# A hybrid attention/RWKV layer with a mixture of experts: the end of the expert stage rewritten, with an early scatter, the residual in PSUM and column-wise down weights

## The chip, the cores and the metric

The kernel runs on one core of one Trainium2 chip. The metric is the device time of one execution in microseconds. The core has TensorE (PE) for matrix products, VectorE (DVE), ScalarE (ACT), GpSimd (POOL) and SyncE (SP), which here issues the transfers from HBM.

## The reference

One decoder layer for 256 tokens of 2048 features in fp32: RMSNorm, one input projection, differential attention beside RWKV-7 time mixing, an output projection and a residual add; then a mixture of 32 SwiGLU experts, and a final RMSNorm. What matters here is the last part:

```python
grp = jnp.argmax(lg, axis=-1)                        # one of 4 groups
top_p, top_i = lax.top_k(jax.nn.softmax(le), 2)      # two of its 8 experts
hdn = jax.nn.silu(xblk @ w_gate[e]) * (xblk @ w_up[e])   # 2048 -> 512
yb = (hdn @ w_down[e]) * row_gate                    # 512 -> 2048
h = h + out.at[row_tok].add(yb)
return h * rsqrt(mean(h * h) + eps) * g_final
```

Each expert's three matrices are 4 MB each, so the expert stage reads 96 chunks of 4 MB, 403 MB in all.

## The kernel before

The first part of the kernel (projections, attention, RWKV, router) is not touched. It leaves the residual in `res`, 128 partitions by two token tiles `t` by 2048 features, and tables of the tokens that each expert got, in `pick` and `pickg` (the latter with the gates).

The expert stage goes over 32 experts, `n` = 0 to 31, in eight batches of four (`i` the batch, `u` the expert in it). Each expert has room for B = 32 tokens; an expert with more would get a further unit in a loop behind a run-time branch (`units > 0`), which is not entered in the profiled execution. The weights pass through a ring of four slots of 4 MB (`ring`, `mslot`), in the order gate, up, down. SyncE issues the load of a chunk as soon as the slot's former content has been read (`m_read`), so three to four chunks are always in flight. The chunk's arrival is counted in `m_ring`.

The order of the work is written out by hand, engine by engine, with semaphores between them; each engine runs its instructions in that order. For one expert TensorE does, in `expert`:

- `gate_up(.., 1)`, the up products: 16 products of 512 columns, four side by side in column strips of 32, with the tokens as stationary operand and the weights moving. An fp32 product is two instructions in the trace, so they are 32 there;
- `gather` and `turn_tokens`, which fetch and turn the next expert's tokens;
- `fold`, which adds the four strips and turns the result;
- then the wait for `m_h`: ScalarE (`gates`, SiLU) and VectorE (`hidden`, multiply) have made `hT`;
- `down`, 16 products into the four strips of PSUM bank 3, one strip for each 512 output columns;
- the next expert's gate products, `gate_up(.., 0)`.

`outputs` on ScalarE and VectorE copies the down result into 32 rows of `yo` for each of the four experts of a batch. Behind the fourth expert, `scatter` multiplies the turned gated picks (`pickT`) with `yo`, eight products of 128 rows and 512 columns, one per token tile and column block `c`, into PSUM banks 4 to 7, and VectorE adds each to `res` (`add`).

The last expert (`last_one`, n = 31) differs before in three things. Ahead of its up products TensorE runs 12 products whose result nobody reads. Its down weights come in two halves (`m_last`, then `m_ring`), each used as it lands. And there is no next expert. Behind the last scatter come, on ScalarE, the load of g_final spread over 128 partitions, a Square with sum over 2048 columns for each token tile, and the square root; on VectorE the reciprocal and a multiply by it and by g_final, in two halves for each tile; SyncE writes out each half.

## Time and profile before

| | us |
|---|---|
| three runs, median | 1580.76 |
| lowest and highest | 1580.16, 1580.87 |
| span of the profiled execution | 1578.8 |
| TensorE busy in the span | 1338.9 (85%) |
| VectorE busy | 454.4 (29%) |
| ScalarE busy | 323.8 (21%) |

The profile gives the span from the first instruction of the execution to its last; a run's device time holds a little more at either end. For the profiled execution only the span is known; the median of the runs is 1.96 us above it. Busy shares are averages over the whole kernel: the weights come at 430 GB/s or so over the last two thirds. A row of the timeline gives the start, the duration, the engine, the line in the kernel, what it writes and reads, the count, and in brackets how long the engine stood idle before and what ended that.

### The profile page before, as it was taken

To read this page: it belongs to the slowest core of one execution; us is meant where nothing else is said; L and a number is where in the kernel's file an instruction comes from. 1 tells how busy PE (TensorE), PEld (TensorE's weight loads), DVE (VectorE), ACT (ScalarE), POOL (GpSimd) and SP (SyncE) were. 2 spreads that over 40 slices of the span, in tenths; PEclk is the share of its full clock that TensorE was granted. 3 is DMA by queue.
4 is the path that set the end of the run, shared out by engine and by line. 5 is a ranking of instruction groups with operands and counts; after the bars stand their busy time and mean duration, and the time that the engine had idled before them with its cause. 6 is when DMAs were issued, how large, how long until landed. Compare 5 with 4: busy or idle time off the path is not lost.

```text
span 1578.8 us, 22501 instructions
## 1 busy us (share of the span) xinstructions
PE 1338.9 (85%) x9378; PEld 722.1 (46%) x9378; DVE 454.4 (29%) x1100; ACT 323.8 (21%) x760; POOL 44.0 (3%) x95
## 2 busy tenths in 40 slices
PE   7999999999999999987776886876876877867776
PEld 6888888888886545422222222222221222222223
DVE  6032646767644641401101101101101101111103
ACT  1013112344422421211111111111111111111112
POOL 3000000001110000000000000000000000000000
PEclk9999999999999999998989888888888888897988
DMA  9433322222334267599999999999999999999996
GB/s 306 162 107 107 107 81 82 81 82 83 108 110 158 87 237 322 204 433 433 429 434 430 433 430 433 430 433 431 433 432 432 432 432 432 432 433 431 433 430 265
DMA packets 62055, 481.06 MB, mean 305 GB/s; under 512 B 8565, under 2 KB 27654, under 8 KB 48934
## 3 DMA queue, kind: packets, MB, share of 16 engines
q1 hardware_dynamic: 61106, 478.89, 74.3%
q10 hardware_dynamic: 884, 1.23, 0.2%
q8 instruction: 49, 0.80, 0.2%
q14 instruction: 16, 0.13, 0.0%
HBM read 478.01 MB, written 2.10 MB: 304 GB/s over the span
## 4 chain that ended last, share of the span: by engine, by line
PE 56%; DMA 41%; DVE 1%; ACT 1%; issue 1%; DVEq 0%; SPq 0%; ACTq 0%
DMA ring<-in_moe_w_gate_dram 22%; DMA ring<-in_moe_w_up_dram 17%; PE ps L960 11%; PE ps L773 9%; PE ps L1203 8%; PE ps L1045 7%; PE ps L1222 3%; PE ps L1179 3%; DMA ring<-in_moe_w_down_dram 2%; PE ps L846 2%; PE ps L989 2%; PE ps L1230 2%; PE ps L834 1%; PE ps L1214 1%; PE ps L852 0%
## 5 line engine op out<-in xcount | busy, mean ns | idle before, releaser
L1203 PE MATMUL ps<-ring,oT 128*32 128x512 f32 x2048 | 333.5, 811 | 205.3 <-DMA ring<-in_moe_w_gate_dram 115.2
L1203 PEld LDWEIGHTS ps<-ring,oT 128*32 128x32 f32 x2048 | 82.6, 142 | 452.1 <-issue 310.6
L960 PE MATMUL ps<-xT,ring 128*128 128x256 f32 x768 | 185.1, 388 | 0.0
L2136 DVE TENSOR_TENSOR oT<-oT,ps 128x128 f32<-128x128 f32 x32 | 9.2, 287 | 582.8 <-ACT oT L1587 582.8
L960 PEld LDWEIGHTS ps<-xT,ring 128*128 128x128 f32 x768 | 140.3, 190 | 20.6
L773 PE MATMUL ps<-xT,ring 128*128 128x256 f32 x640 | 139.5, 380 | 0.0
L773 PEld LDWEIGHTS ps<-xT,ring 128*128 128x128 f32 x640 | 121.2, 190 | 17.8 <-issue 1.5
L1222 PE MATMUL ps<-ring,oT 128*32 128x512 f32 x1024 | 117.9, 600 | 8.7 <-DVE oT L2136 7.8
L1179 PE MATMUL ps<-xT,oT 128*32 128x512 f32 x512 | 115.3, 1030 | 0.4 <-DVE oT L2124 0.4
L1045 PE MATMUL ps<-ring,oT 128*128 128x512 f32 x256 | 113.3, 594 | 0.8 <-ACT oT L1539 0.8
L1214 PEld LDWEIGHTS ps<-fold,oT 128*128 128x128 f32 x512 | 59.6, 192 | 39.7 <-issue 39.7
L1582 ACT COPY oT<-ps 128x512 f32<-128x512 f32 x32 | 18.8, 586 | 283.0 <-PE ps L1203 283.0
L1045 PEld LDWEIGHTS ps<-ring,oT 128*128 128x128 f32 x256 | 47.3, 190 | 53.7 <-issue 52.6
L1579 ACT COPY oT<-ps 128x512 f32<-128x512 f32 x32 | 18.8, 586 | 245.6 <-PE ps L1203 245.6
L2149 DVE TENSOR_TENSOR res<-res,ps 128x512 f32<-128x512 f32 x64 | 44.0, 688 | 79.8 <-PE ps L1230 79.8
L1222 PEld LDWEIGHTS ps<-ring,oT 128*32 128x32 f32 x1024 | 30.5, 110 | 74.7 <-issue 61.2
L1214 PE MATMUL ps<-fold,oT 128*128 128x32 f32 x512 | 62.3, 276 | 0.0
L1230 PE MATMUL ps<-wk,oT 128*128 128x512 f32 x128 | 57.0, 598 | 1.7 <-DVE wk L2142 1.7
L2141 DVE COPY wk<-ps 32x512 f32<-32x512 f32 x32 | 22.0, 688 | 123.2 <-PE ps L1222 123.2
L1179 PEld LDWEIGHTS ps<-xT,oT 128*32 128x32 f32 x512 | 17.2, 119 | 65.8 <-issue 65.3
L846 PE MATMUL ps<-oT 64*64 64x64 f32 (+2 forms) x1024 | 42.6, 221 | 0.0
L1592 ACT COPY wk<-ps 32x512 f32<-32x512 f32 x32 | 18.4, 574 | 109.1 <-PE ps L1222 109.1
(336 smaller groups left out, 1247.1 us busy)
## 6 DMA issues: line engine op xcount, KB each, us to landing
ring<-in_moe_w_gate_dram SPq DMA_DIRECT2D x32, 4096.0 KB, 32.5
ring<-in_moe_w_up_dram SPq DMA_DIRECT2D x31, 4096.0 KB, 33.2
ring<-in_moe_w_down_dram SPq DMA_DIRECT2D x31, 4096.0 KB, 32.5
ring<-in_w_in_dram SPq DMA_DIRECT2D x24, 1024.0 KB, 5.2
ring<-in_w_in_dram SPq DMA_DIRECT2D x32, 768.0 KB, 4.8
ring<-in_w_out_dram SPq DMA_DIRECT2D x16, 1024.0 KB, 5.5
ring<-in_moe_w_up_dram SPq DMA_DIRECT2D x2, 2048.0 KB, 10.9
ring<-in_moe_w_down_dram SPq DMA_DIRECT2D x2, 2048.0 KB, 30.8
```

Of the source, the lines that this page charges most:

```text
L773: last = mm(ps[:, c, 0:S], wv[:, k, c * P:(c + 1) * P], xT[:, kq * KQ + k, :], start=(kq == 0 and k == 0), stop=(kq == 3 and k == KQ - 1))
L846: last = mm(ps[rows, 2 * h, c * width:(c + 1) * width], lhs[rows, c, :], rhs(rows, c), start=True, stop=True)
L960: last = mm(ps[:, 6 + (par + c) % 2, 0:S], wv[:, k, c * P:(c + 1) * P], xT[:, kq * KQ + k, :], start=(kq == 0 and k == 0), stop=(kq == 3 a ...
L989: last = mm(ps[:, 6 + c % 2, 0:S], wv[:, k, c * P:(c + 1) * P], xT[:, kq * KQ + k, :], start=(kq == 0 and k == 0), stop=(kq == 3 and k == ...
L1045: last = mm(ps[:, 4 + t, :], oT[:, half * MT + 4 * u + k, t * P:(t + 1) * P], wv[:, k, :], start=(u == 0 and k == 0), stop=(u == 1 and k = ...
L1179: last = mm(ps[c * B:(c + 1) * B, 0, :], pick[:, t, u * B:(u + 1) * B], cols[:, 4 * c:4 * c + 4, :], start=(t == 0), stop=(t == TT - 1), t ...
L1203: last = mm(ps[c * B:(c + 1) * B, 1 + j, :], xe[:, par, k, :], w[:, k, :], start=(kq == 0), stop=(kq == 3), tile_position=(0, c * B))
L1214: last = mm(ps[:, 3, (2 * f + c) * B:(2 * f + c + 1) * B], part[:, f * P:(f + 1) * P], fold32[:, :], start=True, stop=True)
L1222: last = mm(ps[c * B:(c + 1) * B, 3, :], hT[:, f, :], w[:, f, c * CW:(c + 1) * CW], start=(f == 0), stop=(f == FT - 1), tile_position=(0, ...
L1230: mm(ps[:, 4 + c, :], pickT[rows, t, :], yo[rows, c, :], start=True, stop=True).then_inc(m_sc, 1)
L2141: v.tensor_copy(yo[u * B:(u + 1) * B, 2, :], ps[2 * B:3 * B, 3, :])
L2149: v.tensor_tensor(at, at, ps[:, 4 + c, :], ALU.add).then_inc(m_add, 1)
```

## The change

The end of the expert stage is written anew, in `last_expert` on TensorE, ScalarE and VectorE.

- The 12 products without a reader go.
- The batch of the last four experts is scattered in two parts. Experts 28 to 30 (96 rows) are scattered as soon as expert 30's outputs are there, ahead of expert 31's up products, and added to `res` by VectorE as before. Expert 31 is scattered by itself.
- The residual is put into PSUM by a product with the identity (`held`), and expert 31's scatter accumulates on it (`last_scatter`), so that no add on VectorE follows. The eight pieces lie in banks 4, 5, 6, 7 and 0, 1, 2, 4 (`HBANKS`). The bank of the first is used again for the last, once it has been squared, scaled and copied back.
- The last down weights come in three transfers, by columns (0 and 1 together, 2, 3) and not by rows, and `last_down` uses them one block of 512 columns at a time: four products, one for each quarter of the 512 hidden features, side by side in four strips. Only ScalarE copies the result, and the scatter product, whose stationary operand repeats the picks four times, adds the four strips.
- Squares are summed per piece out of PSUM (`last_squares`), VectorE multiplies each piece by g_final out of PSUM (`last_scaled`), and at the end only the product with the reciprocal is left: three halves on VectorE and one on ScalarE.
- g_final comes as one row of 8 KB into one partition and is spread over 128 partitions by four products with a row of ones, each copied out by ScalarE.
- The loop for further units is adapted to the new slots and counts.

The core of the difference (the order on the three engines stands in the fences below):

```diff
+        grow = mslot(1, FT, D)[0:1, 0, :]
+        gfin = mslot(1, FT, D)[:, 1, :]
+        hg = mslot(1, FT, D)[:, 2:2 + TT, :]
+        LPIECES = ((0, 1), (2,), (3,))
+        LORDER = ((0, 0), (1, 0), (0, 1), (1, 1), (0, 2), (1, 2), (0, 3), (1, 3))
+        HBANKS = ((4, 5, 6, 7), (0, 1, 2, 4))
...
-                for half, done in ((slice(0, MSLOT // 2), m_last), (slice(MSLOT // 2, MSLOT), m_ring[s])):
-                    sp.dma_start(mslot(s, 1, MSLOT)[:, 0, half], wd_t[:, NE - 1, half]).then_inc(done, 16)
+                rows_in = wd_t[:, NE - 1, :].rearrange("p (f n) -> p f n", f=FT)
+                for cs, done in zip(LPIECES, (*m_last, m_ring[s])):
+                    cols = slice(cs[0] * CW, (cs[-1] + 1) * CW)
+                    sp.dma_start(mslot(s, FT, D)[:, :, cols], rows_in[:, :, cols]).then_inc(done, 16)
...
+            def last_down(c, landed):
...
+                pe.wait_ge(m_ya, NE + c)
+                for f in range(FT):
+                    last = mm(ps[f * B:(f + 1) * B, 3, :], hT[:, f, :], w[:, f, c * CW:(c + 1) * CW], start=True, stop=True,
+                              tile_position=(0, f * B))
...
+            def held(t, c):
+                mm(ps[:, HBANKS[t][c], :], ident[:, :], res[:, t, c * CW:(c + 1) * CW], start=True, stop=False)
+
+            def last_scatter(t, c):
+                pe.wait_ge(m_ya, NE + c + 1)
+                mm(ps[:, HBANKS[t][c], :], pickg[:, t, :], yo[:, c, :], start=False, stop=True).then_inc(m_sc, 1)
+
+            def last_expert(landed):
...
+                for t in range(TT):
+                    scatter(i, t, slice(0, 3 * B))
...
+                for c in range(G4):
+                    if c:
+                        pe.wait_ge(m_gb, 2 * c)
+                    mm(ps[:, 0, :], ones[0:1, :], grow[:, c * CW:(c + 1) * CW], start=True, stop=True).then_inc(m_gb, 1)
+                pe.wait_ge(m_add, 8 * NB + 4)
+                for c in range(G4):
+                    held(0, c)
+                pe.wait_ge(m_gb, 2 * G4)
+                held(1, 0)
+                pe.wait_ge(m_p, 2 * n + 1)
+                held(1, 1)
+                gate_up(landed(1), par, 1).then_inc(m_read, 1)
+                fold(n)
+                held(1, 2)
...
-                if u == 3:
-                    for _ in range(12):
-                        mm(ps[:, 0, 0:S], ident[:, :], flat, start=True, stop=True)
...
+            def last_squares(t, c):
+                k = LORDER.index((t, c))
+                act.wait_ge(m_sc, SC + LORDER.index((t, c)) + 1)
+                if k > 1:
+                    act.wait_ge(m_fs, k - 1)
+                a.activation(lastsq[t], ps[:, HBANKS[t][c], :], ACT.Square,
+                             accum_out=ssl[:, t, c:c + 1]).then_inc(m_fs, 1)
...
+            def last_scaled(t, c):
+                dve.wait_ge(m_fs, LORDER.index((t, c)) + 1)
+                cols = slice(c * CW, (c + 1) * CW)
+                v.tensor_tensor(hg[:, t, cols], ps[:, HBANKS[t][c], :], gfin[:, cols], ALU.mult).then_inc(m_hg, 1)
...
-                    v.scalar_tensor_tensor(hg[:, t, cols], res[:, t, cols], rs2[:, t:t + 1], gfin[:, cols], ALU.mult,
-                                           ALU.mult).then_inc(m_fo, 1)
+                    v.tensor_scalar(hg[:, t, cols], hg[:, t, cols], rs2[:, t:t + 1], None, ALU.mult).then_inc(m_fo, 1)
```

Where TensorE stands between the gate products and the up products of expert 31: before, with the products of expert 31's gate (first row, L1203), the filler (L1285), and the up products behind it. A row here is one product, not one instruction of the trace; in brackets are the semaphores that it waits for.

```order
L1203 MATMUL ps<-ring,oT 32x512 [waits expert_slot_landed_2,tokens_feature_major]
L1203 MATMUL ps<-ring,oT 32x512 x15
L1285 MATMUL ps<-causal,ident 128x256 x12
L1203 MATMUL ps<-ring,oT 32x512 [waits expert_slot_landed_3]
L1203 MATMUL ps<-ring,oT 32x512 x15
```

In the changed kernel, at the same place, `gate_up` is L1221, the scatter of experts 28 to 30 is L1248, the turns of the picks L1282, the spread of g_final L1289 and the residual by the identity L1265:

```order
L1221 MATMUL ps<-ring,oT 32x512 x15
L1248 MATMUL ps<-wk,oT 128x512 [waits down_copied_by_vector,scattered_added,down_copied_by_scalar,turned_picks_copied]
L1248 MATMUL ps<-wk,oT 128x512 [waits scattered_added] x7
L1282 MATMUL ps<-ident,oT 128x128 [waits last_picks_ready_turned_copied,tokens_feature_major]
L1282 MATMUL ps<-ident,oT 128x128
L1289 MATMUL ps<-ring,ones 128x512 [waits last_picks_ready_turned_copied,g_final_landed]
L1289 MATMUL ps<-ring,ones 128x512 [waits g_final_spread_copied] x3
L1265 MATMUL ps<-res,ident 128x512 [waits scattered_added]
L1265 MATMUL ps<-res,ident 128x512 x3
L1265 MATMUL ps<-res,ident 128x512 [waits g_final_spread_copied]
L1265 MATMUL ps<-res,ident 128x512 [waits gate_up_copied]
L1221 MATMUL ps<-ring,oT 32x512 [waits expert_slot_landed_3]
```

Eighteen products of 512 columns and two turns now stand ahead of the up products, where twelve of 256 columns stood.

TensorE behind the first down piece of expert 31, to the end of its work, in the changed kernel: `last_down` is L1259, `last_scatter` L1269, and L1265 the last piece of the residual.

```order
L1269 MATMUL ps<-wk,oT 128x512 [waits down_copied_by_scalar]
L1259 MATMUL ps<-ring,oT 32x512 [waits down_copied_by_scalar,last_columns_landed_0]
L1259 MATMUL ps<-ring,oT 32x512 x3
L1269 MATMUL ps<-wk,oT 128x512 [waits down_copied_by_scalar] x2
L1259 MATMUL ps<-ring,oT 32x512 [waits down_copied_by_scalar,last_columns_landed_1]
L1259 MATMUL ps<-ring,oT 32x512 x3
L1269 MATMUL ps<-wk,oT 128x512 [waits down_copied_by_scalar] x2
L1265 MATMUL ps<-res,ident 128x512 [waits scaled_by_g_final_or_back_in_place,final_squares_summed]
L1259 MATMUL ps<-ring,oT 32x512 [waits down_copied_by_scalar,expert_slot_landed_0]
L1259 MATMUL ps<-ring,oT 32x512 x3
L1269 MATMUL ps<-wk,oT 128x512 [waits down_copied_by_scalar] x3
```

The down products, in two runs of eight before, are now cut into four of four, the scatter products stand between them, and each scatter waits for ScalarE's copy of its columns.

ScalarE from the outputs of expert 30 on, in the changed kernel: the load of g_final is its first instruction of the new end, the four copies of the spread (L1705) stand between the two copies of gate and up sums (L1660, L1665), and the copies of the down pieces (L1695) alternate with the squares (L1687).

```order
L1680 COPY wk<-ps 32x512
L1699 DMA ring<-in_g_final_dram 1x2048
L1660 COPY oT<-ps 128x512 [waits expert_chunks_read]
L1702 COPY oT<-ps 128x256 [waits last_picks_ready_turned_copied]
L1705 COPY ring<-ps 128x512 [waits g_final_spread_copied] x4
L1665 COPY oT<-ps 128x512 [waits expert_chunks_read]
L1674 ACTIVATE oT<-ps 128x128 [waits gate_up_folded]
L1708 ACT_TABLE_LOAD
L1708 ACTIVATE small<-small 128x1
L1695 COPY wk<-ps 128x512 [waits last_columns_done]
L1687 ACTIVATE oT,wk<-ps 128x512 [waits scattered]
```

## Rows read from the trace of the kernel before

**Rows 1.** The page: the span, and its DMA busy tenths in 40 slices.

```profile
span 1578.8 us, 22501 instructions
DMA  9433322222334267599999999999999999999996
```

**Rows 2.** The chain that ended last, in order of time: start us, us, what.

```profile
1525.05 33.10 DMA ring<-in_moe_w_down_dram
...
1558.19 1.97 PE ps L1222 x16
...
1561.84 7.12 PE ps L1230 x16
```

**Rows 3.** Timeline, gate products, filler and up products of expert 31.

```profile
1538.81 5.34 PE L1203 MATMUL ps<-ring,oT 128*32 128x512 f32 x32 [3.19 <-DMA ring<-in_moe_w_gate_dram]
...
1544.07 5.45 PE L1285 MATMUL ps<-causal,ident 128*128 128x256 f32 x24
1544.20 0.59 ACT L1579 COPY oT<-ps 128x512 f32<-128x512 f32 x1 [7.35 <-PE ps L1203]
...
1549.45 3.64 PE L1203 MATMUL ps<-ring,oT 128*32 128x512 f32 x32
```

**Rows 4.** Timeline, from the folds of expert 31 to the table load.

```profile
1553.02 1.97 PE L1214 MATMUL ps<-fold,oT 128*128 128x32 f32 x16
...
1555.34 0.29 DVE L2136 TENSOR_TENSOR oT<-oT,ps 128x128 f32<-128x128 f32 x1 [18.25 <-ACT oT L1587]
...
1555.68 1.92 PE L1222 MATMUL ps<-ring,oT 128*32 128x512 f32 x16 [0.69 <-DVE oT L2136]
...
1561.36 1.28 ACT L1617 ACT_TABLE_LOAD   x1
```

**Rows 5.** Timeline, from the last copy of the down result to the end.

```profile
1560.89 0.70 DVE L2142 COPY wk<-ps 32x512 f32<-32x512 f32 x1
...
1561.84 7.11 PE L1230 MATMUL ps<-wk,oT 128*128 128x512 f32 x16 [1.73 <-DVE wk L2142]
...
1562.97 0.69 DVE L2149 TENSOR_TENSOR res<-res,ps 128x512 f32<-128x512 f32 x1 [1.39 <-PE ps L1230]
...
1571.89 4.12 SPq L603 DMA_DIRECT2D out_dram<-oT  x4
...
1573.17 2.48 DVE L2238 SCALAR_TENSOR_TENSOR oT<-res,small,ring 128x1024 f32<-128x1024 f32 x2
```

**Rows 6.** Timeline, the turns of the picks of a batch, and their copy.

```profile
1499.93 0.44 PE L1194 MATMUL ps<-ident,oT 128*128 128x128 f32 x2
...
1500.55 0.38 ACT L1575 COPY oT<-ps 128x256 f32<-128x256 f32 x1
```

**Rows 7.** Groups by line over the kernel: busy us, mean ns, idle before.

```profile
L1658 DVE TENSOR_SCALAR oT<-res,small 128x1024 f32<-128x1024 f32 x4 | 3.0, 798 | 0.1
...
L1550 ACT ACTIVATE wk<-res 128x512 f32<-128x512 f32 x8 | 5.1, 635 | 8.0 <-DVE res L2065 8.0
...
L1322 ACT ACTIVATE ring<-res 128x1024 f32<-128x1024 f32 x2 | 2.1, 1058 | 2.2 <-DMA res<-in_x_dram 2.2
...
L1550 ACT ACTIVATION_READ_ACCUMULATOR wk<-res 128x1 f32 x8 | 1.5, 191 | 0.0
```

**Rows 8.** By stretch: length, busy of PE, PEld, DVE, ACT, POOL, PEclk, DMA share, GB/s.

```profile
1509.60:1538.80 29.20, 21.49 (x132) 6.73 (x133) 1.67 (x3) 3.77 (x7) 0.00 (x0) 0.83 1.00 431
...
1541.00:1544.10 3.10, 3.10 (x21) 0.78 (x13) 0.00 (x0) 0.00 (x0) 0.00 (x0) 0.60 1.04 439
...
1549.50:1558.20 8.70, 7.42 (x67) 3.17 (x66) 0.29 (x1) 0.86 (x2) 0.00 (x0) 1.00 0.81 345
1558.20:1569.00 10.80, 9.02 (x32) 3.37 (x32) 6.21 (x10) 4.93 (x7) 0.00 (x0) 1.00 0.25 99
```

**Rows 9.** DMA issues in the first 30 us: KB each, us to landing.

```profile
ring<-in_rw_w_dram SPq DMA_DIRECT2D x1, 512.0 KB, 15.7
...
wk<-in_da_lambda_q_dram ACTq DMA_DIRECT2D x2, 32.0 KB, 6.4
```

More of the change, by code:

```diff
@@ L399, in hybrid_layer @@
         ssb, q = work(q, TT, D // CW)
+        ssl, q = work(q, TT, G4)
         unit_e, q = work(q, UNITS + 1)
@@ new lines, in held @@
+            def held(t, c):
[4 more added lines that the diff above has]
+            def last_expert(landed):
+                n, i, par = NE - 1, NB - 1, 1
+                pe.wait_ge(m_gtc, NB)
+                pe.wait_ge(m_ya, n + 1)
+                pe.wait_ge(m_yv, n + 1)
+                for t in range(TT):
+                    scatter(i, t, slice(0, 3 * B))
+                pe.wait_ge(m_xe, n + 1)
+                pe.wait_ge(m_lp, TT)
+                for t in range(TT):
+                    last = pe.transpose(ps[:, 0, t * P:(t + 1) * P], pick[:, t, :], ident[:, :])
+                last.then_inc(m_lp, 1)
+                pe.wait_ge(m_gf, 16)
+                pe.wait_ge(m_lp, TT + 2)
+                for c in range(G4):
[12 more added lines that the diff above has]
+                held(1, 2)
+                pe.wait_ge(m_h, n + 1)
+                last_down(0, landed)
+                last_scatter(0, 0)
+                last_down(1, landed)
+                last_scatter(1, 0)
+                last_scatter(0, 1)
+                last_down(2, landed)
+                last_scatter(1, 1)
+                last_scatter(0, 2)
+                pe.wait_ge(m_fs, 1)
+                pe.wait_ge(m_hg, 2)
+                held(1, 3)
+                last_down(3, landed)
+                last_scatter(1, 2)
+                last_scatter(0, 3)
+                last_scatter(1, 3)
@@ L1242, in landed @@
                     return s
+                if last_one:
+                    last_expert(landed)
+                    return
                 if u == 1:
@@ L1593, in outputs, with last_columns, last_expert @@
                 a.copy(yo[u * B:(u + 1) * B, 1, :], ps[B:2 * B, 3, :]).then_inc(m_ya, 1)
+            def last_squares(t, c):
[5 more added lines that the diff above has]
+                             accum_out=ssl[:, t, c:c + 1]).then_inc(m_fs, 1)
+            def last_columns(c):
+                if c < G4 - 1:
+                    act.wait_ge(m_ld, c + 1)
+                else:
+                    act.wait_ge(m_read, NE * CHUNKS)
+                a.copy(yo[:, c, :], ps[:, 3, :]).then_inc(m_ya, 1)
+            def last_expert():
+                n = NE - 1
+                act.dma_start(grow, g_final.rearrange("(a d) -> a d", a=1)).then_inc(m_gf, 16)
+                gate_sum(n)
+                act.wait_ge(m_lp, TT + 1)
+                a.copy(pickg.rearrange("p a b -> p (a b)"), ps[:, 0, 0:S]).then_inc(m_lp, 1)
+                for c in range(G4):
+                    act.wait_ge(m_gb, 2 * c + 1)
+                    a.copy(gfin[:, c * CW:(c + 1) * CW], ps[:, 0, :]).then_inc(m_gb, 1)
+                up_sum(n)
+                gates(n)
+                own.mark(a.activation(small[:, 31:32], eps6, ACT.Sqrt))
+                last_columns(0)
+                last_squares(0, 0)
+                last_columns(1)
+                last_squares(1, 0)
+                last_squares(0, 1)
+                last_columns(2)
+                last_squares(1, 1)
+                last_squares(0, 2)
+                last_columns(3)
+                last_squares(1, 2)
+                last_squares(0, 3)
+                last_squares(1, 3)
+                act.wait_ge(m_sm, 2)
+                a.activation(rs, ss, ACT.Sqrt, bias=eps6, scale=1.0 / D).then_inc(m_fd, 1)
             def expert(i, u, last_one):
+                if last_one:
+                    last_expert()
+                    return
                 n = i * 4 + u
                 sums(n)
-                if not last_one:
-                    tokens(n + 1)
+                tokens(n + 1)
                 if u == 1:
@@ L1615, in _ @@
                 expert(NB - 1, u, u == 3)
-            act.dma_start(gfin, g_final.rearrange("(a d) -> a d", a=1).broadcast_to([P, D])).then_inc(m_gf, 16)
-            own.mark(a.activation(small[:, 31:32], eps6, ACT.Sqrt))
-            for t in range(TT):
-                act.wait_ge(m_add, 8 * NB + 4 * t)
-                a.activation(squares[:, t, :], res[:, t, :], ACT.Square, accum_out=ss[:, t:t + 1]).then_inc(m_fs, 1)
-                act.wait_ge(m_fs, t + 1)
-                a.activation(rs[:, t:t + 1], ss[:, t:t + 1], ACT.Sqrt, bias=eps6, scale=1.0 / D).then_inc(m_fd, 1)
             with act.If(units > 0):
@@ L2205, in _ @@
                 expert(NB - 1, u, True)
-            dve.wait_ge(m_add, 8 * NB + 4)
             with dve.If(units > 0):
-                dve.wait_ge(m_fd, TT)
+                dve.wait_ge(m_fd, 1)
+                for t in range(TT):
+                    for c in range(G4):
+                        if t or c:
+                            last = v.tensor_copy(res[:, t, c * CW:(c + 1) * CW], ps[:, HBANKS[t][c], :])
+                last.then_inc(m_hg, 1)
                 with dve.Fori(0, UNITS) as u:
```

116 lines of the change are left out of this document (79 added, 37 removed).

## The prediction

> **What bounds the kernel now.** I read the page's span and DMA slices first, then the chain of waits, then the timeline of the last forty microseconds, and last the clock and DMA share by stretch. The slices say that from the eighteenth of forty on the DMA engines are busy nine tenths or more [rows 1]: the whole expert stage is a stream of weights. The chain says the same of the end: it waits for the last down weights, issued at 1525.05 us and landed 33.10 us later, at 1558.15; behind them stand 1.97 us of down products, the copies, 7.12 us of scatter products, and the final norm [rows 2]. The span ends at 1578.8, so 20.6 us lie behind the last landing, and that is what a rewritten end can shorten.
>
> The other thing to see is what TensorE does before that landing. Its products with the gate weights of expert 31 end at 1544.1. Then come 24 filler instructions of 5.45 us, whose results nobody reads, and at 1549.45 the up products start, which take 3.64 us [rows 3]. From their start to the start of the down products it is 6.23 us (1549.45 to 1555.68), through a copy, the folds, the activation and the multiply [rows 4]. The start of the down products is the point to follow: everything behind it needs it, and in the kernel before it is ready 2.5 us ahead of the last landing. So TensorE has about 5.4 us to give away between the gate and up products of expert 31, plus those 2.5 us, and no more.
>
> **The prices.** A product of 512 columns on the full array is two instructions, and eight of them take 7.11 us [rows 5], which with 0.25 us for the last one's drain makes 0.86 us each. Its reader starts 1.13 us after the product does (1561.84 to 1562.97), that is 0.27 us after its last column [rows 2, 5]. From a VectorE end to a product with a 128-wide stationary tile it is 0.25 us (1561.59 to 1561.84); to one with a 32-wide tile it is 0.05 us (1555.63 to 1555.68) [rows 2, 4, 5]. A ScalarE copy of 128x512 out of PSUM is 0.59 us [rows 3]. A quarter of the down products is four products that run side by side in four column strips; half of them (eight) takes 1.92 us with the drain [rows 4], so a quarter takes 0.86 us plus drain.
>
> **Part one, the work put ahead of the up products.** The new order puts all of this between the gate and up products of expert 31, in TensorE's in-order stream:
> - eight scatter products of experts 28 to 30, 6.86 us. Their adds on VectorE cost 0.69 us each, less than a product, and hold nothing up;
> - two turns of the picks, 0.44 us, their ScalarE copy, 0.38 us [rows 6], and the way back to TensorE, 0.25 us: 1.07 us;
> - the spread of g_final. All four products write PSUM bank 0, so each of the last three waits for the copy of the one before: 0.86 + 0.27 + 0.59 + 0.25 = 1.97 us for each of three, and 0.86 us for the fourth, 6.77 us;
> - six products by the identity that put pieces of the residual into PSUM, 5.16 us.
>
> Together 19.86 us from 1544.1, so the up products start at 1563.96 in place of 1549.45. The filler that goes gives 5.45 us back, which is in that difference. **+14.5 us.** The up weights have landed long before, and so have the last down weights at 1558.15: the DMA stream, which bounds the kernel before, has then been idle for some 6 us when TensorE first reads the up weights. Nothing covers this.
>
> Between up products and down products nothing changes but one identity product behind the folds. It runs while ScalarE and VectorE make the hidden values; the folds end about 5.4 us after the start of the up products, so it ends at 6.3 where the path took 6.23 [rows 4]. **+0.1 us.** The new copy of the picks and the table load of 1.28 us [rows 4] lie beside TensorE work; the load ends just before the first down piece is ready. If it were much longer it would count.
>
> **Part two, the end itself.** Counted from the start of the first down piece, at about 1570.3, TensorE has four down pieces, eight scatters and one identity product, thirteen times 0.86 us = 11.2 us. On top lie the first hand-over (0.27 + 0.59 + 0.25 = 1.1 us) and a gap of 0.25 us at each of the three later copies, since ScalarE's copy ends just when the product before has run out: 13.0 us. The squares (0.64 us and 0.19 us for the accumulator [rows 7]) and the copies fit between on ScalarE; only the last two squares queue, and the last one ends at 14.1. Then the sum over pieces, about 0.2 us, with the square root (0.29 us) beside VectorE's last product with g_final (0.69 us), and the reciprocal: 15.25. The three scalings on VectorE are of the kind of L1658, 0.80 us each, the fourth lies beside them on ScalarE at about 1.06 us [rows 7], so 17.7. Before, from the end of the last VectorE instruction (1573.17 + 2.48 = 1575.65 [rows 5]) to the end of the span it is 3.15 us; now two output transfers are issued back to back there, another 0.35 us. That makes 21.2 us. Before, from the start of the down products (1555.68) to the end it is 23.1 us. **-1.9 us.** The gain is small because a half that waited for its weights is replaced by a chain in which TensorE and ScalarE take turns; and each of the column pieces needs a full scatter product afterwards, as before.
>
> The cut of the last chunk into three transfers, with runs of 4 and 2 KB in place of 16, I cost at nothing: even several microseconds later than 1558.15 they would land ahead of 1570.
>
> **The sum.** 14.5 + 0.1 - 1.9 = +12.7 us. The profiled span of 1578.8 becomes 1591.5; the median of the runs, 1580.76, lies 1.96 us above that span, and the same distance gives **1593.5 us**. If every hand-over is 0.05 us instead of 0.25 (eight of them on the path) and the scalings are a little faster, it is +10.5; if each of the dozen hand-overs costs 0.2 us more, +15. The forecast's own range is therefore 1591.3 to 1595.8.
>
> **The rivals.**
> *The clock falls.* TensorE's granted clock is 1.00 from 1544.1 on, through gaps of up to 1.7 us; between 1541.0 and 1544.1, after a wait of 3.2 us for gate weights, it is 0.60, that is mostly the lower level of 1.2 GHz, and over the last full expert before it is 0.83 [rows 8]. At the lower level the 32 instructions of the gate products took 5.34 us where the up products took 3.64 [rows 3]: some 1.7 us lost in one spell. The change removes the filler and puts four turns with ScalarE in, in which TensorE stands still for more than half of 2 us. For it: the filler is gone. Against it: gaps of this size did not bring the clock down between 1549.5 and 1569. Two spells cost 3.4 us: 1597. The Trainium skill, page "TensorE: Matmul & The Clock Gate", section "A second HAM failure mode: psum-queue depth-cycling", holds that a TensorE that pauses often and briefly while PSUM banks change hands swings between the two clocks; by that rule this rival happens, but this trace does not yet show it for gaps so short. I give it 0.2.
>
> *g_final comes late.* Its 8 KB are now asked for at about 1537, on ScalarE's queue, while some 8 MB of weights (the last two chunks) are still under way for SyncE's queue, and TensorE waits for them before the spread, needed at 1552. If they came behind the weights, the spread would start at 1558.2 and all would move by 6 us: 1599.6. Against it: early in the kernel ScalarE's small loads took 6.4 us from issue to landing while a 512 KB load of SyncE took 15.7 [rows 9]; they do not queue behind it. 0.06.
>
> *The preparation is hidden after all.* This one ends on the other side. If the products of part one took no more than the 5.4 us from 1544.1 to 1549.5 (one-row products or identity products being far cheaper than 0.86 us, or pulled ahead into the wait before 1538.8), part one would be zero and only the -1.9 us would be left: 1578.9, not slower. It decides at a preparation of about 7.3 us (5.4 and the 1.9 that the end gives). Against it: TensorE's time goes by columns streamed, 512 in each, and the scatters alone fill 6.86 us. 0.06, of which 0.02 for more than 0.2% faster, should the hand-overs be short too.
>
> *Part of it is cheaper than it looks*, for instance a spread that is quicker: +6 to +10, 1587 to 1591. 0.06.
>
> **How the numbers follow.** The forecast itself has 0.62. The range has to hold 8 in 10: from 1589, which cuts off the hidden case and half of the cheaper one, to 1600, which takes in the clock and the late g_final. About 0.2% (3.2 us) is what a measurement of this kernel can tell from no change. Slower by more has 0.94, the same 0.04, faster 0.02.
>
> **What would show it.** In the profile of the changed kernel the up products (the second 32 of expert 31) should start at 1563 to 1565, with TensorE and not a DMA as what came before; between 1552 and 1559 four products should stand about 2 us apart with ScalarE copies between; the last down transfer should have landed near 1558 with no reader for more than 10 us; the first down piece should start near 1570 and the span should end some 21 us later, near 1591.5. The chain of waits should lose its last DMA piece and run over TensorE from 1544. An up product that starts before 1555 would make the prediction wrong; one that starts on time with a longer end would mean that the clock or the hand-overs were mis-sized.

## The result, and the profile after

The changed kernel takes 1599.19 us (median of 4 runs, 1595.53 to 1601.78), the kernel before beside it 1580.46 (4 runs, 1579.69 to 1580.87): ratio 1.0116, 95% interval 1.0104 to 1.0128, 18.7 us slower. The forecast was 1593.5 with a range from 1589 to 1600. The profiled execution of the changed kernel is its slowest, 1601.78, with a span of 1599.9; that is 21.1 us above the 1578.8 of before, and 8.4 more than the 12.7 of the sum. What the profile shows below is thus a long execution and not the median one. The runs of the changed kernel are 6 us apart where those of before agree within 1.2.

TensorE's work from expert 31's gate products to the first down piece, in the timeline of the changed kernel, with ScalarE's copies of the spread between:

```profile
1538.61 6.55 PE L1221 MATMUL ps<-ring,oT 128*32 128x512 f32 x32 [3.79 <-DMA ring<-in_moe_w_gate_dram]
1545.09 7.13 PE L1248 MATMUL ps<-wk,oT 96*128 96x512 f32 x16
...
1552.06 0.38 PE L1282 MATMUL ps<-ident,oT 128*128 128x128 f32 x2
...
1553.00 1.09 PE L1289 MATMUL ps<-ring,ones 1*128 1x512 f32 x2 [0.55 <-ACT oT L1702]
1554.13 0.59 ACT L1705 COPY ring<-ps 128x512 f32<-128x512 f32 x1 [1.27 <-PE ps L1289]
...
1554.77 2.07 PE L1289 MATMUL ps<-ring,ones 1*128 1x512 f32 x2 [0.68 <-ACT ring L1705]
1556.87 0.58 ACT L1705 COPY ring<-ps 128x512 f32<-128x512 f32 x1 [2.16 <-PE ps L1289]
...
1557.51 2.07 PE L1289 MATMUL ps<-ring,ones 1*128 1x512 f32 x2 [0.68 <-ACT ring L1705]
...
1560.26 2.07 PE L1289 MATMUL ps<-ring,ones 1*128 1x512 f32 x2 [0.68 <-ACT ring L1705]
1562.26 8.46 PE L1265 MATMUL ps<-res,ident 128*128 128x512 f32 x12
...
1570.65 3.64 PE L1221 MATMUL ps<-ring,oT 128*32 128x512 f32 x32
1574.22 1.97 PE L1232 MATMUL ps<-fold,oT 128*128 128x32 f32 x16
...
1577.06 1.07 PE L1259 MATMUL ps<-ring,oT 128*32 128x512 f32 x8
```

Against [rows 3, 4]: the up products start 21.2 us later (1570.65 for 1549.45), and what stands in the bracket of each row behind the gate products is ScalarE or nothing, never a transfer. The chain of waits says it in other words: its last DMA piece is that of the gate weights, landed at 1538.5, and from there it runs over TensorE. The last transfer of down weights was issued at 1526.57 and took 32.1 us, so it landed at 1558.7; the first reader of any of them comes at 1577.06.

The new thing is in the durations. The first product of the spread takes 1.09 us, each of the next three 2.07; the six identity products (12 instructions) 8.46 us where the same number at the price of [rows 5] would take 5.2. The granted clock by stretch says why (same columns as [rows 8]; the third number from the end is the clock):

```profile
1553.00:1556.00 3.00, 2.32 (x4) 0.76 (x4) 0.00 (x0) 0.59 (x1) 0.00 (x0) 0.79 1.05 388
1556.00:1559.00 3.00, 2.33 (x3) 0.50 (x2) 0.00 (x0) 0.58 (x1) 0.00 (x0) 0.50 0.47 178
1559.00:1562.00 3.00, 2.33 (x3) 0.50 (x2) 0.00 (x0) 0.58 (x1) 0.00 (x0) 0.50 0.00 0
```

A mean of 0.79 in the first stretch says that the clock fell near 1554.7, behind the first product of the spread; it stayed at 1.2 GHz until about 1568.4, two thirds through the identity products. [rows 8] had 1.00, that is 2.4 GHz, there. And the end, VectorE's last instructions and the four output issues of the changed kernel:

```profile
1591.24 0.68 DVE L2317 TENSOR_TENSOR ring<-ps,ring 128x512 f32<-128x512 f32 x1
...
1592.16 2.08 DVE L2399 TENSOR_SCALAR ring<-ring,small 128x1024 f32<-128x1024 f32 x3
1592.94 2.92 SPq L621 DMA_DIRECT2D out_dram<-ring  x4
```

The scalings are over at 1594.24, but the span ends at 1599.9, 5.7 us behind, where it was 3.15 before. From the first output issue to the end it is 6.96 us here and 6.91 us before (1571.89 to 1578.8 [rows 5]).

### The profile page after: what moved, and what is told of

Read it like the earlier page. It is cut to its first block, busy times and chain, and to the rows that moved or that the text cites. A ratio compares the mean times of both kernels' runs of the same rounds, so it can differ in the third digit from the quotient of the medians.

```text
span 1599.9 us, 22578 instructions
## 1 busy us (share of the span) xinstructions
PE 1361.3 (85%) x9396; PEld 726.2 (45%) x9396; DVE 456.9 (29%) x1108; ACT 329.7 (21%) x779; POOL 43.9 (3%) x95
## 4 chain that ended last, share of the span: by engine, by line
PE 58%; DMA 39%; ACT 1%; DVE 1%; issue 1%; DVEq 0%; SPq 0%; ACTq 0%
DMA ring<-in_moe_w_gate_dram 22%; DMA ring<-in_moe_w_up_dram 16%; PE ps L978 11%; PE ps L791 9%; PE ps L1221 8%; PE ps L1063 7%; PE ps L1197 3%; PE ps L1240 3%; PE ps L864 2%; PE ps L1007 2%; PE ps L1248 2%; PE ps L1232 1%; PE ps L852 1%; PE ps L1265 1%; PE ps L870 0%
## 5 line engine op out<-in xcount | busy, mean ns | idle before, releaser
L1221 PE MATMUL ps<-ring,oT 128*32 128x512 f32 x2048 | 335.2, 815 | 204.2 <-DMA ring<-in_moe_w_gate_dram 110.3
L1221 PEld LDWEIGHTS ps<-ring,oT 128*32 128x32 f32 x2048 | 82.6, 143 | 453.1 <-issue 308.5
L1665 ACT COPY oT<-ps 128x512 f32<-128x512 f32 x32 | 18.7, 585 | 294.9 <-PE ps L1221 294.9
L1660 ACT COPY oT<-ps 128x512 f32<-128x512 f32 x32 | 18.7, 585 | 237.5 <-PE ps L1221 237.5
L1248 PE MATMUL ps<-wk,oT 128*128 128x512 f32 (+1 forms) x128 | 57.1, 599 | 0.0
```

The costliest lines, as they stand in the source:

```text
L1221: last = mm(ps[c * B:(c + 1) * B, 1 + j, :], xe[:, par, k, :], w[:, k, :], start=(kq == 0), stop=(kq == 3), tile_position=(0, c * B))
L1248: mm(ps[:, 4 + c, :], pickT[rows, t, :], yo[rows, c, :], start=True, stop=True).then_inc(m_sc, 1)
```

## The experiments

Each change is against the changed kernel unless something else is said. Two questions: what brought the clock down, and which part of the 18.7 us is whose. All times are medians beside runs of the kernel before on the same chip, at 1580.6 to 1581.0.

**Filler between the spread products.**

```diff
                     mm(ps[:, 0, :], ones[0:1, :], grow[:, c * CW:(c + 1) * CW], start=True, stop=True).then_inc(m_gb, 1)
+                    if c < G4 - 1:
+                        for _ in range(2):
+                            mm(ps[:, 2, 0:S], ident[:, :], flat, start=True, stop=True)
```

> The changed kernel with two 256-column filler products (0.43 us each, into bank 2, read by nobody) behind each of the first three g_final spread products, so that TensorE does not stand still while ScalarE copies. Theory (the pauses of the spread bring the granted clock down): the spread keeps the full clock, its cycle is about 2.0 us in place of 2.75, the six identity products take 5.2 us in place of 8.4, the up products of expert 31 start near 1565 in place of 1570.7, and the time is about 1593 (5 to 6 us less than 1599), with less scatter between runs. Rival (the clock falls there whatever TensorE does, as an echo of the wait for the gate weights): up products near 1570, time 1598 to 1600.

Measured: 1599.2 us, with four runs at 1596.5, 1596.7, 1601.7 and 1602.9. The profiled execution is one of the short ones; in it the clock is 1.00 from 1547 on and the up products start at 1565.7, as expected; the time is 3.7 us above the expected 1593 all the same, since that sum gave too little to what follows them (31 us here and in the changed kernel). The median did not move. The runs stand in two pairs some 5 us apart, about what a fall to half clock costs in the changed kernel (2.6 us in the spread, 3.2 in the identity products). So filled pauses probably do not keep the clock up in every execution; no profile was taken of a long one.

**Two banks for the spread.**

```diff
-                    if c:
-                        pe.wait_ge(m_gb, 2 * c)
-                    mm(ps[:, 0, :], ones[0:1, :], ...
+                    if c == 1:
+                        pe.wait_ge(m_p, 2 * n + 1)
+                    if c > 1:
+                        pe.wait_ge(m_gc, c - 1)
+                    mm(ps[:, c % 2, :], ones[0:1, :], ...
```

> The changed kernel with the spread products of g_final alternating between PSUM banks 0 and 1, so that a product waits only for the copy two back. Theory: the spread is bound by products, about 4 us in place of 9.3, with hardly a pause, so that the clock stays up too: up products near 1561.5, time 1589 to 1591. Rival (the bank waits are not what costs; the copies on ScalarE pace it anyway, or the clock falls all the same): 1595 or more.

Measured: 1596.24 us (1595.35 to 1597.33). The timeline and the clock of this kernel:

```profile
1552.96 5.54 PE L1292 MATMUL ps<-ring,ones 1*128 1x512 f32 x8 [0.55 <-ACT oT L1704]
1558.44 6.91 PE L1266 MATMUL ps<-res,ident 128*128 128x512 f32 x12
```

```profile
1553.00:1556.00 3.00, 3.00 (x6) 1.34 (x7) 0.00 (x0) 1.17 (x2) 0.00 (x0) 0.77 1.05 385
1556.00:1559.00 3.00, 3.00 (x4) 0.91 (x4) 0.00 (x0) 1.04 (x2) 0.00 (x0) 0.50 0.45 170
```

The waits are gone and TensorE is busy all 3.00 of 3.00 us, and the clock falls to 0.50 all the same. The up products start at 1565.28, 3.8 us behind the expected 1561.5, and that is the clock: 5.54 us for some 3.4 in the spread, 6.91 for 5.3 in the identity products. The rest of the 6 us by which 1590 was missed lies behind the up products, where this expectation too gave too little. So this fall needs no pause, and the products themselves are left to suspect: those of the spread are the only ones in the kernel's end that drive one row of the array.

**The spread with full rows.** It spreads a block of the slot, g_final's row and 127 rows of old weights, in place of g_final alone, at the same waits and banks.

```diff
-                    mm(ps[:, 0, :], ones[0:1, :], grow[:, c * CW:(c + 1) * CW], start=True, stop=True).then_inc(m_gb, 1)
+                    mm(ps[:, 0, :], ones[:, :], mslot(1, FT, D)[:, 0, c * CW:(c + 1) * CW], start=True, stop=True).then_inc(m_gb, 1)
```

> The changed kernel whose four spread products take 128 rows (a full tile of ones and a full block of the slot) where they took one; same waits, same banks, same copies. What is spread is then not g_final, so the output is off by that. Theory (the products that drive one row only are what lets the clock fall there): spread cycle 1.8 to 2.0 us, up products near 1565, every run at 1593 to 1596. Rival (the pauses while ScalarE copies, or an echo of the gate products at half clock): up products near 1570 in some executions, runs from 1595 to 1602 as with the changed kernel.

Measured: 1594.45 us, four runs within 0.8 (1593.86 to 1594.67).

```profile
1553.87 1.13 PE L1289 MATMUL ps<-ring,ones 128*128 128x512 f32 x2 [0.68 <-ACT ring L1705]
1555.67 1.12 PE L1289 MATMUL ps<-ring,ones 128*128 128x512 f32 x2 [0.68 <-ACT ring L1705]
...
1558.44 5.31 PE L1265 MATMUL ps<-res,ident 128*128 128x512 f32 x12
1563.68 3.64 PE L1221 MATMUL ps<-ring,oT 128*32 128x512 f32 x32
```

```profile
1553.00:1556.00 3.00, 1.65 (x4) 0.59 (x4) 0.00 (x0) 1.17 (x2) 0.00 (x0) 1.00 1.05 386
1556.00:1559.00 3.00, 2.32 (x6) 0.81 (x5) 0.00 (x0) 0.95 (x2) 0.00 (x0) 1.00 0.41 156
```

TensorE is busy for 1.65 of 3.00 us there, less than in any kernel above, and the clock is 1.00. The number of rows differs, and with it the values that are multiplied; the instructions, columns, waits and banks are the same. The cycle is 1.80 us. From this kernel to the changed one (1599.19) it is 4.7 us. That is what the one-row products cost through the clock, give or take the 1.0 us by which the gate products end later in some executions.

**The same tested in the kernel before**, whose filler is cut to one row:

```diff
-                        mm(ps[:, 0, 0:S], ident[:, :], flat, start=True, stop=True)
+                        mm(ps[:, 0, 0:S], ident[0:1, :], flat[0:1, :], start=True, stop=True)
```

> The kernel before, whose 24 filler instructions now take one row of 128 (stationary 1x128, moving 1x256) where they took all; same count, columns, bank and place, results still read by nobody. Theory (back-to-back products of one row let the granted clock fall, as in the spread of g_final): the filler or the up products behind it run partly at the lower level, the up products start and end later than 1549.45 and 1553.1 by 1 to 5 us in some executions, and the time is 1581 to 1586 with more scatter than before. Rival (rows do not matter; the spread's clock fell for another reason): 1580.6, and the profile shows 1.00 from 1544 on.

Measured: 1583.8 us median of 11 runs, spread from 1579.94 to 1585.97, beside 1581.01 (1580.23 to 1581.96); ratio 1.0014 (1.0005 to 1.0023). The profiled execution is one of the short ones, 1581.82.

```profile
1544.42 5.44 PE L1285 MATMUL ps<-causal,ident 1*128 1x256 f32 x24
1549.79 5.34 PE L1203 MATMUL ps<-ring,oT 128*32 128x512 f32 x32
```

```profile
1550.00:1553.00 3.00, 3.00 (x16) 0.65 (x12) 0.00 (x0) 0.00 (x0) 0.00 (x0) 0.50 1.00 426
```

The filler runs at the full clock, the up products behind it start at half, 5.34 us for the 3.64 of [rows 3]. In this kernel and in the one with two banks one-row products, with TensorE not standing still, bring the clock down, here 5.5 us after they begin, just as they end, and there 1.7. That it does not happen in every execution is read from the times alone: the shortest are like those of before, the longest 4 us above the longest of before.

**No filler at all**, in the kernel before:

```diff
-                if u == 3:
-                    for _ in range(12):
-                        mm(ps[:, 0, 0:S], ident[:, :], flat, start=True, stop=True)
```

> The kernel before without its 24 filler instructions. Theory (they hold up the clock but fill a wait for weights): up products at the landing, about 1548.6, end still set by the last down weights at 1558.2; if the clock stays up without them, 1580.5, no change. Rival (the filler is what keeps the clock up in the end, and the changed kernel lost it): folds, down and scatter products partly at half clock, 1583 to 1588.

Measured: 1580.08 us median of 10 runs beside 1580.78, ratio 0.9999 (0.9989 to 1.0008): no change, as the theory had it. Two of the ten runs are at 1582.4 and 1582.6, and the profiled one shows the rival's picture (up products 6.24 us behind a wait of 3.69). The filler buys the tail of the distribution, not the median. The change gave up nothing by dropping it: the early scatters stand in its place, and the clock is 0.97 from 1544.1 to 1552.

**Up products first**: the call of `gate_up` with the folds stands ahead of the spread and six `held` calls, and ScalarE's copies in the matching order.

```diff
+                gate_up(landed(1), par, 1).then_inc(m_read, 1)
+                fold(n)
                 pe.wait_ge(m_gf, 16)
...
-                gate_up(landed(1), par, 1).then_inc(m_read, 1)
-                fold(n)
```

> The changed kernel with the up products and folds of expert 31 moved ahead of the spread and of six identity products (behind the early scatters); the same work in another order. Theory (what counts is the sum of TensorE's work between the gate products and the first down piece, not where the up products stand): up products at 1553, but the first down piece still at 1570 to 1576, only 1 us earlier than before for like clocks; time 1592 to 1599. Rival (the late up products are the cause by themselves): first down piece near 1560, time 1583 to 1586.

Measured: 1598.5 us (1597.17 to 1598.79). From its chain (start, us, what):

```profile
1551.60 3.57 PE ps L1221 x32
...
1565.41 8.87 PE ps L1265 x14
1574.28 1.04 PE ps L1259 x8
```

The up products start 19 us earlier than in the changed kernel, the first down piece 2.8 us earlier. The profiled execution ends 2.9 us earlier (span 1597.0 for 1599.9), and the medians are 0.7 us apart. It is the amount of work on TensorE ahead of the first down piece that counts.

**g_final by a transfer**, repeated over 128 partitions, from the same place; no spread products, no copies:

```diff
-                act.dma_start(grow, g_final.rearrange("(a d) -> a d", a=1)).then_inc(m_gf, 16)
+                act.dma_start(gfin, g_final.rearrange("(a d) -> a d", a=1).broadcast_to([P, D])).then_inc(m_gf, 16)
```

> The changed kernel with g_final brought by one transfer repeated over 128 partitions (1 MB, from the same place on ScalarE's queue) in place of the four spread products and their copies. Theory: the 6.8 us (9.3 in the profiled run) of the spread and the clock's fall in it go; the weights land 2.4 us later, near 1560.5, and up products at 1558 still do not wait for them: first down piece near 1564.5, time 1586.5 to 1588. Rival (the transfer delays the up weights and down weights so that a DMA ends the wait again): time above 1590.

Measured: 1587.9 us (1587.71 to 1588.92), 11.3 less than the changed kernel.

```profile
1551.51 5.39 PE L1265 MATMUL ps<-res,ident 128*128 128x512 f32 x12 [0.65 <-DVE res L2265]
1556.83 3.64 PE L1221 MATMUL ps<-ring,oT 128*32 128x512 f32 x32
...
1563.24 1.06 PE L1259 MATMUL ps<-ring,oT 128*32 128x512 f32 x8
```

There is no DMA in the chain behind the gate weights. The spread by a product is thus worth 11.3 us of the 18.7. By the full-row kernel (1594.45) that parts into 6.6 us of its own time, which the prediction had at 6.77, and 4.7 for the clock that it took down for itself and the identity products.

**Without the residual in PSUM** either; the output lacks the residual.

```diff
             def held(t, c):
-                mm(ps[:, HBANKS[t][c], :], ident[:, :], res[:, t, c * CW:(c + 1) * CW], start=True, stop=False)
+                pass
```

> The kernel with g_final by a transfer, and besides without the eight identity products that put the residual into PSUM; the output lacks the residual. Theory (each product on TensorE's path costs its 0.86 us): six fewer ahead of the up products and one fewer in the end are 6.0 us, the one behind the folds is hidden: 1587.9 - 6.0 = 1581.9, up products near 1551.6. Rival (ScalarE's squares and copies pace the end, and the early ones are partly hidden): 1584 or more.

Measured: 1583.8 us (10 runs, 1583.03 to 1584.39), 4.1 less and not 6.0. TensorE's rows, the clock and ScalarE's rows:

```profile
1558.80 1.07 PE L1259 MATMUL ps<-ring,oT 128*32 128x512 f32 x8 [0.69 <-DVE oT L2252]
1560.57 2.07 PE L1269 MATMUL ps<-wk,oT 128*128 128x512 f32 x2 [0.70 <-ACT wk L1689]
1562.57 1.51 PE L1259 MATMUL ps<-ring,oT 128*32 128x512 f32 x8
```

```profile
1559.00:1562.00 3.00, 2.30 (x10) 0.50 (x2) 0.00 (x0) 1.51 (x3) 0.00 (x0) 0.69 0.28 109
1562.00:1565.00 3.00, 3.00 (x12) 0.70 (x12) 1.29 (x2) 1.27 (x3) 0.00 (x0) 0.75 0.00 0
```

```profile
1558.14 0.28 ACT L1668 ACTIVATE oT<-ps 128x128 f32<-128x128 f32 x1 [1.30 <-PE ps L1232]
1558.44 1.28 ACT L1699 ACT_TABLE_LOAD   x1
1559.73 0.20 ACT L1699 ACTIVATE small<-small 128x1 f32<-128x1 f32 x1
1559.93 0.59 ACT L1689 COPY wk<-ps 128x512 f32<-128x512 f32 x1
```

From the gate products to the first down piece it is 5.5 us less than in the kernel with g_final by a transfer (19.5 for 25.0), a little more than the six products' 5.2. The rest is clock: it falls near 1560.1, and the first scatter product takes 2.07 us for 1.12 there, the second down piece 1.51 for 1.07, 1.4 us together. The gate weights landed 1.1 us later, too. The table load costs nothing yet: it ends just as the first down piece is done, and the copy starts 1.13 us behind the start of its product, as in the changed kernel (1.14).

This fall matters for the question above, since the kernel has no one-row product left. TensorE stood still twice shortly before, 0.69 and 0.70 us, with eight down instructions between; in the kernel with g_final by a transfer an identity product fills the first of the two pauses, and the clock stays at 1.00. So one-row products and waits of 3 us and more are not the only ways to the lower clock. Whether the two pauses are the reason here is not shown, since no run fills them.

What still lies between this kernel and the one before shows in the profiled executions: the first down piece is 3.1 us later than before (1558.80 for 1555.68), for the early scatter and the turns of the picks that stand in the place of the filler, and for gate products that start 0.5 us later; and from there to the end it is 23.4 us for 23.1.

**Root and scaling for each token tile**, on top of g_final by a transfer:

```diff
-                v.tensor_reduce(ss, ssl, AX.X, ALU.add).then_inc(m_sm, 1)
+                v.tensor_reduce(ss[:, 0:1], ssl[:, 0, :], AX.X, ALU.add).then_inc(m_sm, 1)
```

> The kernel with g_final by a transfer, with sum, root, reciprocal and scaling made for each token tile, so that tile 0's first half goes out before tile 1's last square. Theory (the end is set by the first output transfer's issue plus the 2 MB that follow, 6.95 us in both kernels): first issue about 0.8 us earlier, end 0.8 us earlier: 1587.1. Rival (the end is set by the last scaling, which now comes later on VectorE): 1588 to 1589.

Measured: 1587.98 us against 1587.9, no difference. Counted from the first down piece (1564.66, against 1563.31 in the kernel it is built on) the first output is issued 15.3 us later in place of 15.8, but the span ends 22.6 in place of 22.8: from first issue to end it is 7.4 us. The last scaling is over at 1582.5, 4.8 us ahead of the end, and the DMA engines carry the 2 MB without a gap from 1580.8 to 1586, so the rival's last scaling is not shown to bind; what the 0.4 us are stays open. That the end follows the first issue is borne out by the other kernels: before 6.9 us, the changed kernel 7.0, with g_final by a transfer 7.0 (1579.12 to 1586.1), full-row spread 6.9 (1585.97 to 1592.9). As a lever of its own the root for each tile was worth nothing measurable.

**A version that beats both.** It takes from the change the early scatter of experts 28 to 30, put ahead of expert 31's gate products, and the picks repeated four times; it leaves the spread and the residual products out and keeps the row halves of the down weights. The four column blocks of expert 31's down result already lie in four strips of 32 partitions. They are copied as one tile, and each scatter product takes the 32 rows of its strip:

```diff
+            def last_scatter():
...
+                        rows = slice(c * B, (c + 1) * B)
+                        mm(ps[:, 4 * (1 - t) + c, :], pickg[rows, t, :], yo[rows, 0, :], start=True, stop=True,
+                           tile_position=(c * B, 0)).then_inc(m_sc, 1)
```

> A new end built on the kernel before: experts 28 to 30 are scattered early, ahead of expert 31's gate products, in place of the filler; the last down result is copied by ScalarE as one tile of 128 rows (0.59 us for 1.4); and expert 31's eight scatter products take 32 rows each, in four row strips side by side, into eight banks (about 2 us for 7.1), with the residual added on VectorE as before; squares by halves of 1024 on ScalarE. Theory (the end before is bound by TensorE's 7.1 us of scatter and then by VectorE): last add at about 1567.7 for 1569.7, first output near 1569.3, end 1576.3; time 1578.2, about 2.5 us less than before. Rival (the strips do not run side by side for fp32 products of 512 columns, or VectorE's adds and scalings, 10.5 us from 1562, bound it anyway): 1580 to 1581.

Measured: 1577.37 us, median of 11 runs (1576.87 to 1578.13), beside 1580.62; ratio 0.9978 (0.9969 to 0.9987), 3.3 us faster than the kernel before and 21.8 than the changed one. Its timeline:

```profile
1535.73 7.10 PE L1234 MATMUL ps<-wk,oT 96*128 96x512 f32 x16 [1.72 <-DVE wk L2193]
...
1542.76 3.64 PE L1207 MATMUL ps<-ring,oT 128*32 128x512 f32 x32
...
1548.20 3.64 PE L1207 MATMUL ps<-ring,oT 128*32 128x512 f32 x32 [1.43 <-DMA ring<-in_moe_w_up_dram]
...
1557.95 1.92 PE L1226 MATMUL ps<-ring,oT 128*32 128x512 f32 x16 [1.60 <-DMA ring<-in_moe_w_down_dram]
1559.94 0.58 ACT L1635 COPY wk<-ps 128x512 f32<-128x512 f32 x1 [5.89 <-PE ps L1226]
...
1560.58 2.00 PE L1249 MATMUL ps<-wk,oT 32*128 32x512 f32 x16 [0.70 <-ACT wk L1635]
...
1561.74 4.27 DVE L2205 TENSOR_TENSOR res<-res,ps 128x512 f32<-128x512 f32 x7 [7.37 <-PE ps L1249]
```

The early scatter starts in the wait for the gate weights. It pushes the gate products 4 us back, to 1542.76, but they then take 3.64 us for 5.34, and the up products still wait 1.43 us for their weights, so it is free there. TensorE did not stand idle right before the gate products, and the clock is 1.00 throughout. The last down weights end a wait again at 1557.95. The sixteen scatter instructions take 2.00 us where [rows 5] has 7.11, and VectorE, back to back from 1561.74, is the new bound.

The same with the early scatter behind the gate products, where the change has it:

```diff
-                    if before_last:
-                        early_scatter()
...
                 if last_one:
+                    early_scatter()
```

> The same with the early scatter behind expert 31's gate products, as the change has it. Theory (TensorE's order up to the last down products decides by what they are late): up products at about 1551 in place of 1548.6, second half of the down products about 0.8 to 1 us late, time 0.8 to 1 us above the run beside it. Rival (the slack of 2.5 us ahead of the last weights takes it): no difference.

Measured: 1578.84 us (11 runs, 1577.63 to 1579.99), 1.5 above the run beside it; the ratio to before is 0.9989 (0.998 to 0.9998). In its profiled execution the down products start at 1556.25, run through in 3.69 us and end at the same time as in the other order, so the slack just holds there; the median says that in others it does not, though none of those was profiled. A place in the queue that follows a wait is worth more than one that follows work.

## Why the prediction was right, and where it was off

- **The number was right in part by luck.** The forecast's own range, 1591.3 to 1595.8, missed the 1599.19. The wide range held it with 0.8 us to spare, since it had been drawn out for two rivals, one of which came in part; two of the four runs lie above 1600.
- **Part one (+14.5 us) was the cause.** The up products were put at 1563.96 from rows of before. With the clock up, in the full-row kernel, they start at 1563.68. Its time, 1594.45, is 1.0 us above the 1593.5 of the sum. The pause in each cycle of the spread was a little too dear in the sum: the cycle is 1.80 us for 1.97, since the way back from ScalarE to the next product takes 0.04 us and not 0.25, with a 128-wide stationary tile too. That only the amount of work counts, and that a transfer no longer does, is shown by the kernel with the up products first and by the chain.
- **The clock had too small a chance and too low a price.** "Gaps of this size did not bring the clock down" holds for the gaps of [rows 8], and the full-row kernel with its 0.68 us pauses bears it out, while the kernel without the residual had a fall behind two such pauses. But the argument looked at pauses only, and the spread brought a kind of product that [rows 3 to 8] do not contain, of one row. I gave the fall 0.2 and 3.4 us; in the profiled execution it cost 5.8, 2.6 us in the spread (9.3 for 6.8) and 3.2 in the identity products (8.4 for 5.2), and by the median against the full-row kernel 4.7. The price was that of two spells like the gate products'; here the lower level lasted some 13.7 us, from 1554.7 to 1568.4, through most of the identity products. The times of the changed kernel (1601.8, 1600.8, 1597.6, 1595.5) suggest that it fell in more than one execution. The rival drew on the Trainium skill, "TensorE: Matmul & The Clock Gate", section "A second HAM failure mode: psum-queue depth-cycling", which has the clock swing where TensorE pauses briefly and often while PSUM banks change hands. The outcome came as that rule has it, but its reason is not borne out for the spread: with the pauses kept and the rows filled the clock stays, with the pauses gone and one row it falls. The fall in the kernel without the residual is the only one here that the rule could cover, and no run tests it.
- **Another 1.0 us came from the gate products**, 6.55 us for 5.34. Their clock was 0.50 almost to their end in this execution; in those of before and of the full-row kernel it was 1.00 for a part of them.
- **Part two (-1.9 us) was mis-sized.** The chain to the last square was right: 14.07 us from the first down piece, against 14.1. The scalings ended at 17.2 (17.7). But from VectorE's end to the end of the span it is 5.7 us and not 3.5. Before, the four issues were 1.2 to 1.4 us apart, about the time that 512 KB take at the 400 GB/s or so of this stretch, so that each half landed 2.6 to 2.8 us after its issue and the end came 3.1 us after the last. Now they are 0.4 to 0.7 us apart, the halves queue behind each other and land 2.6 to 4.8 us after their issues, and the 2 MB go out behind the first issue, 6.96 us to the end. The term that failed is the 3.5 us: it was taken from VectorE's end, where the first issue sets the time. The end took 22.8 us in place of 21.2, so the whole rewrite of it gained 0.3 us and not 1.9.
- **g_final's load** did not come late: what TensorE waited for at 1553.00 was ScalarE's copy of the picks. The preparation was not hidden, and nothing pointed that way.
- In sum for the profiled executions: 12.7 forecast, + 6.7 for the clock ahead of the up products (the gate products' 1.0 in it), + 0.1 between, + 1.6 in the end, 21.1 measured. The median difference, 18.7, is 2.4 us less than that; the likely reason is that the clock does not fall in every execution.

## What to carry to other kernels

An end that waits for a transfer has a small budget of engine time ahead of the landing; add up all that a rewrite moves there against the gap between two landings before counting what it saves behind them, since here 19.9 us went into some 8. A copy by products with an identity or a row of ones is not free on TensorE: it costs 0.86 us for each 512 columns here, and the one-row kind can cost the clock of what follows. Where a product has 32 rows of depth, put the operands where four of them lie in different strips, and use the waits that stand in the queue already for the work to be moved ahead.

## What the runs showed of the hardware

- Products of one row brought the granted clock down to 0.50 although TensorE was busy all the time (3.00 of 3.00 us), in the two-bank kernel and behind the one-row filler; products of 128 rows at 1.65 busy of 3.00 us left it at 1.00. By the times not in every execution: the one-row filler gave 1579.94 to 1585.97, and the profiled execution with a filler between the spread products kept 1.00.
- A fall without a one-row product: in the kernel without the residual, near 1560.1, behind two pauses of 0.69 and 0.70 us (0.69 and 0.75 from 1559 to 1565).
- Eight fp32 products of 32 rows and 512 columns in four row strips, into eight banks, take 2.00 us, eight of 128 rows 7.11 [rows 5]. Each carries its own semaphore increment.
- Writing 2 MB of output in four transfers takes 6.9 to 7.0 us from the first issue to the end of the span, in twelve of the thirteen kernels (7.4 in the one with the root for each tile), whether the issues are 1.2 to 1.4 us apart as before or 0.4 to 0.7 as in the changed kernel.
